# Experts' weights in transfers of one step (1 MB) with a semaphore and half a place each, in place of two steps a transfer

### Which function is being tuned?

```python
def moe(h, router_w, router_b, moe_w1, moe_b1, moe_w2, moe_b2):
    ...
    for e in range(N_EXPERTS):                       # 32
        hid = xt @ moe_w1[e] + moe_b1[e]             # w1[e]: 1024 x 2048 float32, 8.39 MB
        act = clamped_swiglu(hid[:, :D_FF], hid[:, D_FF:])
        out = out + combine[:, e:e + 1] * (act @ moe_w2[e] + moe_b2[e])   # w2[e]: 1024 x 1024, 4.19 MB
```

### What was edited?

Each transfer brings one step. A transfer has a semaphore of its own for each half of a place (the slot's `w_here`, or one of four `ahead_here`), TensorE waits for it at every step, and SyncE waits for one step of `w_free` before each. The order of steps and the place of each are as before. In the source, a partition's piece of a transfer was 16 KB in a row (two rows of w1, or four of w2) and is now 8 KB.

```diff
--- before.py
+++ after.py
@@ -196,7 +196,7 @@
         w_here = [sem(f"w_here{i}") for i in range(RING)]
         w_free = sem("w_free")
         AHEAD = 2
-        ahead_here = [sem(f"ahead_here{i}") for i in range(AHEAD)]
+        ahead_here = [sem(f"ahead_here{i}") for i in range(2 * AHEAD)]
 
 
         ld_par, ld_conf, ld_gdn, ld_small = [sem(f"ld_{n}") for n in ("par", "conf", "gdn", "small")]
@@ -495,16 +495,16 @@
             p = place_of(e, i // 2)
             return ring[:, PAIRS[p][i % 2], :] if p < len(PAIRS) else ahead[:, 2 * (p - len(PAIRS)) + i % 2, :]
 
-        def place_here(e, i):
-
-            p = place_of(e, i)
-            return w_here[PAIRS[p][0]] if p < len(PAIRS) else ahead_here[p - len(PAIRS)]
+        def step_here(e, i):
+
+            p = place_of(e, i // 2)
+            return w_here[PAIRS[p][i % 2]] if p < len(PAIRS) else ahead_here[2 * (p - len(PAIRS)) + i % 2]
 
         def here_count(e, i):
 
-            p = place_of(e, i)
-            before = BASE[PAIRS[p][0]] if p < len(PAIRS) else 0
-            return 16 * (before + (len(PAIRS) * e + i) // PLACES + 1) if warm(e) else e * 16 + 16 * (before + 1 - WARM // 4)
+            p = place_of(e, i // 2)
+            before = BASE[PAIRS[p][i % 2]] if p < len(PAIRS) else 0
+            return 16 * (before + (len(PAIRS) * e + i // 2) // PLACES + 1) if warm(e) else e * 16 + 16 * (before + 1 - WARM // 4)
 
         def flat3(ap):
             return ap.rearrange("p k n -> p (k n)")
@@ -1115,8 +1115,7 @@
                           start=(t == 0), stop=(t == TT - 1))
             last.then_inc(counts_done, 1)
             def w_wait(e, i):
-                if i % 2 == 0:
-                    pe.wait_ge(place_here(e, i // 2), here_count(e, i // 2))
+                pe.wait_ge(step_here(e, i), here_count(e, i))
 
             def turn_gates():
 
@@ -1354,41 +1353,39 @@
             w2 = d["moe_w2"][0].rearrange("e (h p k) n -> p e h k n", p=P, k=4)
 
             def expert_in(e, ready):
-                for i in range(len(PAIRS)):
-                    p = place_of(e, i)
+                for i in range(EPI):
                     ready(i)
-                    src = w1[:, e, i, :, :] if i < KC // 2 else w2[:, e, i - KC // 2, :, :]
-                    if p < len(PAIRS):
-                        dst = ring[:, PAIRS[p][0]:PAIRS[p][0] + 2, :]
-                    else:
-                        dst = ahead[:, 2 * (p - len(PAIRS)):2 * (p - len(PAIRS)) + 2, :]
-                    dst = dst.rearrange("p a n -> p (a n)").rearrange("p (k n) -> p k n", k=src.shape[1])
-                    sp.dma_start(dst, src).then_inc(place_here(e, i), 16)
+                    src = w1[:, e, i // 2, i % 2, :] if i < KC else w2[:, e, (i - KC) // 2, 2 * (i % 2):2 * (i % 2) + 2, :]
+                    dst = step_rows(e, i)
+                    if i >= KC:
+                        dst = dst.rearrange("p (k n) -> p k n", k=2)
+                    sp.dma_start(dst, src).then_inc(step_here(e, i), 16)
 
             def first_ready(i):
-                for s_ in PAIRS[i]:
-                    if s_ in MEM_SLOTS:
+                s_ = PAIRS[i // 2][i % 2]
+                if s_ in MEM_SLOTS:
+                    if i % 2 == 0 or PAIRS[i // 2][0] not in MEM_SLOTS:
                         sp.wait_ge(stores, 48)
                         sp.wait_ge(xo_made, 2 * XH)
-                    else:
-                        sp.wait_ge(*piece_read(LAST[s_]))
+                else:
+                    sp.wait_ge(*piece_read(LAST[s_]))
 
             def warm_ready(n):
 
-                if n < len(PAIRS):
+                if n < EPI:
                     first_ready(n)
-                elif n == len(PAIRS):
+                elif n == EPI:
                     sp.wait_ge(proj_done, J_XO + KC)
-                elif n < PLACES:
+                elif n == EPI + 2:
                     sp.wait_ge(b1_made, 1)
-                else:
-                    sp.wait_ge(w_free, 2 * (n - PLACES) + 2)
+                elif n >= 2 * PLACES:
+                    sp.wait_ge(w_free, n - 2 * PLACES + 1)
 
             for e in range(WARM):
-                expert_in(e, lambda i: warm_ready(len(PAIRS) * e + i))
-            expert_in(WARM, lambda i: sp.wait_ge(w_free, 2 * (len(PAIRS) * WARM - PLACES + i) + 2))
+                expert_in(e, lambda i: warm_ready(EPI * e + i))
+            expert_in(WARM, lambda i: sp.wait_ge(w_free, EPI * WARM - 2 * PLACES + i + 1))
             with sp.Fori(WARM + 1, E) as e:
-                expert_in(e, lambda i: sp.wait_ge(w_free, e * EPI - EPI + (2 * i + 2)))
+                expert_in(e, lambda i: sp.wait_ge(w_free, e * EPI - EPI + (i + 1)))
             sp.wait_ge(y_dve, 1)
             sp.wait_ge(y_act, 1)
             sp.dma_start(d["out_y_p"][0, 0:P], y_rows[:, 0, :]).then_inc(stores, 16)
```

### What does the profiler show before the change?

One profiled execution on the slowest core, in us unless ns is written; L12 is line 12 of the kernel. 1 busy time (PEld: TensorE's weight loads), 2 busy tenths in 40 slices (PEclk: granted clock), 3 DMA queues, 4 the chain that ended last, 5 costly groups with the idle time before them and its releaser, 6 DMA issues.

```text
span 1791.0 us, 25368 instructions
## 1 busy us (share of the span) xinstructions
PE 1649.7 (92%) x9760; PEld 954.3 (53%) x9761; DVE 715.9 (40%) x1750; ACT 359.3 (20%) x993; POOL 127.0 (7%) x164
## 2 busy tenths in 40 slices
PE   7998998899989999887999899999898999999897
PEld 6665787688878577666343343443333333333333
DVE  4564687777543321423233232332323232322223
ACT  2333435545232100211011001101101010101012
POOL 2000112121222000040000000000000000000000
PEclk9998999999999999998999999999999999999999
DMA  8772654452333263585899999999999999999995
GB/s 204 155 123 46 93 99 100 72 100 91 117 111 130 92 203 118 182 297 224 365 425 426 425 423 371 429 428 430 429 429 427 428 430 429 429 428 428 429 428 222
DMA packets 102239, 502.11 MB, mean 280 GB/s; under 512 B 7601, under 2 KB 69458, under 8 KB 77408
## 3 DMA queue, kind: packets, MB, share of 16 engines
q1 hardware_dynamic: 95266, 484.23, 72.4%
q0 software_dynamic: 2704, 9.70, 1.9%
q10 hardware_dynamic: 4177, 6.92, 1.2%
HBM read 492.25 MB, written 9.43 MB: 280 GB/s over the span
## 4 chain that ended last, share of the span: by engine, by line
PE 62%; DMA 26%; DVE 6%; ACT 2%; issue 2%; ACTq 0%; POOL 0%; DVEq 0%; SPq 0%; POOLq 0%
DMA ring<-in_moe_w 26%; PE bank L1157 15%; PE bank L607 12%; PE bank L678 9%; PE bank L1174 5%; PE bank L699 3%; PE bank L843 1%; PE bank L938 1%; PE bank L936 1%; PE bank L900 1%; PE bank L576 1%; PE bank L1208 1%; PE bank L796 1%; PE bank L926 1%; PE bank L1209 1%
## 5 line engine op out<-in xcount | busy, mean ns | idle before, releaser
L1157 PE MATMUL bank<-ring,arena 128*64 128x512 f32 x1920 | 443.7, 603 | 38.5 <-DMA ring<-in_moe_w 38.4
L1157 PEld LDWEIGHTS bank<-ring,arena 128*64 128x64 f32 x1920 | 132.0, 138 | 296.2 <-issue 214.2
L1174 PE MATMUL bank<-ring,arena 128*64 128x512 f32 x960 | 212.6, 595 | 16.7 <-ACT arena L2531 16.7
L2072 DVE TENSOR_TENSOR xT<-xT,bank 128x288 f32<-128x288 f32 x256 | 99.2, 449 | 274.8 <-PE bank L1209 266.9
L678 PE MATMUL bank<-hT,ring 128*128 128x288 f32 x640 | 171.7, 411 | 1.4 <-ACT arena L2281 1.4
L1174 PEld LDWEIGHTS bank<-ring,arena 128*64 128x64 f32 x960 | 68.0, 137 | 137.6 <-issue 133.5
L678 PEld LDWEIGHTS bank<-hT,ring 128*128 128x128 f32 x640 | 116.7, 193 | 27.7 <-issue 2.1
L607 PE MATMUL bank<-hT,ring 128*128 128x288 f32 x496 | 127.6, 414 | 0.0
L2529 ACT ACTIVATE arena<-arena 128x512 f32<-128x512 f32 x32 | 20.2, 630 | 523.5 <-DVE arena L2021 523.5
L1656 DVE SCALAR_TENSOR_TENSOR SC<-arena,prm,SC 128x256 f32<-128x256 f32 x240 | 113.2, 535 | 1.1
L607 PEld LDWEIGHTS bank<-hT,ring 128*128 128x128 f32 x496 | 93.6, 192 | 32.2 <-issue 7.5
(11 more groups left out here) (384 smaller groups left out, 1934.5 us busy)
## 6 DMA issues: line engine op xcount, KB each, us to landing
ring<-in_moe_w SPq DMA_DIRECT2D x180, 2048.0 KB, 22.8
ring<-in_w_in SPq DMA_DIRECT2D x32, 1024.0 KB, 10.1
arena<-in_moe_w SPq DMA_DIRECT2D x12, 2048.0 KB, 15.0
ring<-in_xa_kv SPq DMA_DIRECT2D x8, 1024.0 KB, 5.6
ring<-in_cache_mem_k SPq DMA_DIRECT2D x8, 1024.0 KB, 5.0
ring<-in_cache_mem_v SPq DMA_DIRECT2D x8, 1024.0 KB, 5.0
ring<-in_state_gdn POOLq DMA_DIRECT2D x8, 512.0 KB, 6.0
out_state_s<-ring POOLq DMA_DIRECT2D x8, 512.0 KB, 4.0
```

What stands on the lines that cost most here:

```text
L1157: last = mm(half_of(1 + q // 2, q % 2), x[:, k, :], rows[:, 512 * q:512 * (q + 1)], start=False, stop=(k == KC - 1), skip_group_check=True)
L1174: last = mm(half_of(b, n), act_T[:, f % 4, CAP * (f // 4):CAP * (f // 4 + 1)], rows[:, o:o + 512], start=(f == 0), stop=(f == FC - 1), ski ...
L2072: tt(xT[:, c, :], xT[:, c, :], bank[SCATTER[c % 4]][:, 0:T], ALU.add).then_inc(scat_add, 1)
```

### How fast was the old version?

| | |
|---|---|
| time, median of 3 runs | 1792.46 us (1792.19 to 1793.73) |
| the profiled execution's own time | 1792.71 us |
| its span in the profile | 1791.0 us |
| TensorE matmul busy | 1649.7 us (92%) |
| VectorE busy | 715.9 us (40%) |
| ScalarE busy | 359.3 us (20%) |
| HBM traffic | 492.25 MB read, 9.43 MB written, 280 GB/s over the span |
| chain that ended last | PE 62%, DMA 26%, DVE 6%, ACT 2%, issue 2% |
| experts' weight transfers | 192 of 2048 KB; 180 into the ring (median 22.8 us from issue to landing), 12 into the arena (15.0 us) |

### Did it help?

Run time stayed within half a per cent, up by 0.41%.

The changed kernel took 1800.78 us (median of 5 runs, 1798.92 to 1801.74) against 1792.19 us for the kernel before (5 runs, 1791.45 to 1793.73): 8.6 us more, 0.48% by the two medians. The ratio of the fast runs of both kernels, which isn't formed as the quotient of the medians, is 1.0041 with a 95% interval of 1.003 to 1.0051.

A forecast was written before the change was run, and what follows sets the result against it. The transfer engines were taken to bound the kernel from about 1121 us to the last expert. 1792.5 us - 3 (lead 2, tail 1) + 2 (rate) = 1791.5 us, with a range of 1787 to 1799 us.

The forecast's parts named there:

- the transfer engines bound the kernel from about 1121 us on: From about 1121 us to the last expert: engines always busy at 429 GB/s, TensorE only taking what has landed.
- The added waits of TensorE and issues of SyncE: In the bound stretch: extra waits and issues have slack; no time was counted for them.
- The rate: Saturated stream: 8 KB pieces, with twice the packets and completions, cost 0.6% or 4 us, taken as 2 us.
- large packets may hide part of it: Saturated stream: large packets may hide part of the fixed price per packet, so 2 us was taken, not 4.
- The strongest case for the other side: Saturated stream: 8 ns per packet costs 1.3% or 8 us, ending near 1798 us; chance of slower 0.28.
- Twice the completions: Saturated stream: smaller pieces bring twice the packets and completions, counted within the rate's loss of 2 us.
- The gain: Whole expert stage: a longer lead and a shorter tail together save 3 us.
- lead: Dry stretch, 1069 to 1095 us: places released by halves let the stream gain about 2 us, kept to the end.
- tail: Last expert: the first half of each pair lands 2.45 us earlier and work starts sooner, about 1 us less.

### Why was the prediction wrong?

The main cause: the experts' weights come in a saturated stream, and cutting each partition's piece from 16 KB to 8 KB lowered its rate from 428 to 422 GB/s. With 8 KB pieces but the old 2 MB transfers, semaphores and waits, the kernel moved 210.93 MB in the 500 us from 1200 to 1700 us, where the changed kernel moved 210.92 MB and the kernel before 214.21 MB, and took 1804.49 us against 1794.15 us.

- **That the transfer engines bound the kernel from about 1121 us on, so that the end moves with the stream of bytes, held.** They are busy at a share of 1.01 in both traces, and the end moved with the stream: the last output matmuls began 8.5 us later and the span grew by 8.5 us. The added waits of TensorE and issues of SyncE were expected to have slack, and no time shows up for them: the stream's rate is the same 422 GB/s with 1 MB and with 2 MB transfers, as long as pieces are 8 KB, and with 8 KB pieces the kernels with the added waits and issues are the faster ones.
- **The rate was the step that failed, by its size: the price of the smaller packets.** The prediction took a loss of 2 us. It had it from rates read off short stretches of the kernel before. Measured: in the kernel before, 276.6 MB moved from 1121 to 1780 us. At 428.4 GB/s (214.21 MB in 500 us) that is 645.7 us, at 421.8 (210.92 MB) it is 655.8 us, so 10.1 us. Three things made the forecast too small. First, it read 418 GB/s for 4 KB packets out of cells of a quarter of a microsecond, from two transfers of 1 MB; with 4 KB pieces over 500 us the rate was 410 GB/s. Second, its sum was off: 4 ns is how much longer a 4 KB packet takes an engine at 418 than at 429 GB/s, but the 16 KB rate already pays for one packet in four. Per added packet the same two rates give 5.4 ns, and 5.6 us over 640 us in place of 4. Measured are 9.5 ns. Third, it halved its own figure because "large packets may hide part of it". No hiding shows: from 16 to 8 KB the added time is 9.5 ns per added packet, from 16 to 4 KB it is 9.4 ns.
- **The strongest case for the other side, which named this, was nearly right.** It took 8 ns per packet from the 1 KB packets and ended near 1798 us. Those packets ran for about 8 us, longer than the 4 KB ones, and gave the better price; but their rates of 350 to 370 GB/s allow anything from 6.5 to 9 ns, so that it came so close is in part luck.
- **"Twice the completions" cost nothing that shows.** The 8 KB kernels with 1612 and with 3219 small packets in 500 us moved the same bytes. The Trainium skill, "DMA: Bandwidth & Descriptors", section "Anatomy of one DMA — SWDGE (gpsimd) path", says of transfers issued from GpSimd that the write of the semaphore on this chip is itself nearly free. The trace agrees, for transfers issued from SyncE.
- **The gain was about as forecast in sum.** The forecast was 3 us, 2 of lead and 1 of tail. When the changed kernel was made to wait for and release whole places (2 MB each, in place of halves of 1 MB) again, it took 1803.21 us, unaltered beside it 1800.47 us: 2.7 us, a rough figure, as the intervals of the two ratios overlap. Two kernels with 8 KB pieces and one layout, 2 MB transfers and whole places in the one, 1 MB and halves in the other, took 1804.49 and 1800.17 us, 4.3 us apart. The tail of the last expert shows 0.8 us of this, close to the 1 us forecast: halves land 2.49 us apart, and work on the first goes on while the second comes.
- **The lead came about as forecast, but not where the prediction put it.** The prediction took 2 us from a stretch in which the stream ran dry (347 GB/s from 1069 to 1095 us). Counted from the experts' first matmul, at which 386.4 MB are still to come in every trace, the lead is there within 20 us: 380.87 MB to come with halves, 381.67 MB when the changed kernel waits for whole places, so 0.80 MB or 1.9 us. The dry stretch tells little of it. Two kernels with 8 KB pieces and whole places hardly have it (412 and 420 GB/s), and one with 8 KB pieces and halves still has some of it (383). That last one had 275.92 MB to come after 272 us, no less than the 275.90 MB of a kernel with whole places, so its lead was gone by then; the changed kernel had 275.19. The slower stream would explain why the dry stretch shrank: 220 us after the first matmul the kernel before had 1.5 MB less to come than the 8 KB kernel that waits for whole places, and after 272 us, its dry stretch behind it, 0.3 MB more. A stream less far ahead meets fewer places that aren't free yet.

Together, from the experts' first matmul to the end: the kernel before took 941.9 us in its trace, the changed kernel 948.9, so 7.0 us more. The rate costs 10.1 us. After 272 us the changed kernel has 1.39 MB less to come than the kernel before, which gives 3.3 us back (in part because the kernel before stood dry just then), and the shorter tail gives 0.8. A term that the prediction didn't have costs 1.1 us: the landing that the tail hangs on comes with 4.42 MB left to move and not 4.90. In the same trace the engines end unevenly, their share taking 6 us to fall from full to nothing and not 2; that the one comes of the other is argued and not shown. That makes 7.1 us. In a second trace of the changed kernel 4.71 MB were left at that landing, and it took 948.1 us.

The other 1.5 us of the 8.5 between the spans lie ahead of the experts. Their first matmul came at 850.56 us and not at 849.08, and the first expert transfer, before which nothing was changed that could delay it, was issued at 784.8 us and not at 783.1. Over the seven traces with transfers of 128 partitions that first matmul lies anywhere from 847.88 to 852.84 us. This scatter may be why the medians of three measurements put kernels with halves 8.6, 7.7 and 6.0 us over the kernel before; that isn't shown.

A rival cause, that the gaps between the 8 KB pieces in HBM cost the rate, fell: with each 1 MB read without gaps the kernel moved 211.00 MB in the same 500 us and took 1800.17 us.

### What carries over to other kernels?

In a stage whose DMA share stands at 1.0, look first at the packets: a change of granularity that shortens the contiguous piece per partition is paid on every byte, while the gain of finer waits is had once, at the start and the tail. Here 8 more packets per engine and 2 MB cost 10 us over 276.6 MB, and finer places and waits gave some 3 to 4 us back. Read a rate for a packet size from a stretch as long as one can find, not from the plateau of a single 1 MB transfer. And when two traces are compared at one time on the clock, first see how far apart they were before the changed part began: here it was 1.5 us of 8.5.

### What did the runs show of the hardware?

The price of a packet in a saturated stream was 9.5 ns between 16 KB and 8 KB pieces and 9.4 ns between 16 KB and 4 KB, so nothing shows that larger packets hide a part of it. An estimate goes further: 8 packets at 9.4 ns taken off the 4895 ns that 16 KB pieces need for 2 MB leave 4820 ns, which would be 435 GB/s for the 16 engines. The Trainium skill, "DMA: Bandwidth & Descriptors", section "Where 436 GB/s comes from", puts the ceiling of the ports into SBUF at 435.2 GB/s. The estimate agrees with it; no run here reached that rate. By the estimate even 16 KB pieces lose 1.5%.

The DMA share doesn't show any of this. Over 500 us it reads 1.01 at 428, at 422 and at 288 GB/s, and 1.03 at 410: it says that the engines are taken, not that they move what they could.

Transfers into 64 partitions each, with 16 KB pieces, were the surprise: 233 GB/s from 1121 to 1180 us with all engines busy, and 2113 us for the whole kernel. What slows them isn't settled.
